# Attention queries reversed when they are transposed, and the position bias added by VectorE instead of by a matrix product per map

### What is the reference?

```python
# first kind, 8 heads: one map each (own block only, as SEQ == MOBA_BLOCK)
logits = jnp.einsum('hqd,hqtld->hqtl', qblk, k_sel) * scale
logits = logits + bias_ht[h_i[..., None], rel_bucket(dist)]
logits = jnp.where(mask, logits, NEG_INF)             # mask: dist >= 0
p = jax.nn.softmax(logits.reshape(H, Q_BLOCK, -1), axis=-1)
out = jnp.einsum('hqtl,hqtld->hqd', p, v_sel)
# second kind, 4 heads: two maps each
logits = jnp.einsum('bhmqd,bhmsd->bhmqs', qblk, kt) * scale
logits = jnp.where(dist >= 0, logits + bias[None, :, None], NEG_INF)
p = jax.nn.softmax(logits, axis=-1)
attn = p[:, :, 0] - lam * p[:, :, 1]
out = jnp.einsum('bhqs,bhsd->bhqd', attn, vt)
```

### Which lines change?

The queries' transposes multiply by the mirror matrix instead of the identity, so every score map comes out with its query rows reversed within each tile, as the bias lies. TensorE's bias product is gone; VectorE adds bank and bias into SBUF with one 128 x 384 instruction, which frees the bank, and takes the maxima from there. ScalarE's exponential works in place in SBUF and signals `maps_raised`. The transposes of the probabilities multiply by the mirror too, which puts the queries in order again. The row sums of the first kind's heads are also reversed: two small products with the mirror (`sums_turn`) turn them, and VectorE takes the reciprocal from PSUM. Two waits for the last map ahead of the probability copies are gone.

```diff
 def tensor_attention(k, pe):
+    pe.wait_ge(S["mirror_landed"], 16)
     for n in range(0, 2 * KD, 2):
...
-                mm = pe.e.transpose(k.bank[u.b][...], k.proj[:, t, cs], k.ident[:, :])
+                mm = pe.e.transpose(k.bank[u.b][...], k.proj[:, t, cs],
+                                    k.mirror[:, :] if n < KD else k.ident[:, :])
...
-    pe.wait_ge(S["bias_spread"], 32)
-    pe.wait_ge(S["mirror_landed"], 16)
...
-        pe.e.matmul(o[:, 0:3 * P], k.mirror[:, :], k.bias[:, head, :], start=True, stop=False, skip_group_check=True)
-        pe.e.matmul(o[:, 0:SEQ], q[:, P:SEQ], key, start=False, stop=False, skip_group_check=True)
-        pe.e.matmul(o[:, SEQ:SEQ + P], q[:, 0:P], key[:, 0:P], start=False, stop=True, skip_group_check=True).then_inc(
-            pe.up(k.filled[u.b]), 1)
+        pe.e.matmul(o[:, 0:SEQ], q[:, P:SEQ], key, start=True, stop=True)
+        pe.e.matmul(o[:, SEQ:SEQ + P], q[:, 0:P], key[:, 0:P], start=True, stop=True).then_inc(pe.up(k.filled[u.b]), 1)
...
         if h < A_HEADS:
-            pe.wait_ge(*k.uses["scores", m].emptied)
+            pe.wait_ge(S["maps_raised"], MAP_ORDER.index(m) + 1)
...
-            mm = pe.e.transpose(k.bank[u.b][...], k.scores[:, m, c * P:(c + 1) * P], k.ident[:, :])
+            mm = pe.e.transpose(k.bank[u.b][...], k.scores[:, m, c * P:(c + 1) * P], k.mirror[:, :])
         mm.then_inc(pe.up(k.filled[u.b]), 1)
+    u = k.use("sums_turn", 4 + len(HEAD_ORDER) % 4)
+    pe.wait_ge(k.emptied[u.b], u.n - 1)
+    for t in range(NT):
+        mm = pe.e.matmul(k.bank[u.b][:, t * A_HEADS:(t + 1) * A_HEADS], k.mirror[:, :], k.sums[:, t, 0:A_HEADS], start=True,
+                         stop=True)
+    mm.then_inc(pe.up(k.filled[u.b]), 1)
     tensor_mem_piece(k, pe, 12)

 def scalar_attention(k, act):
...
-            x = act.e.activation(k.scores[:, m, lo:hi], k.bank[u.b][:, lo:hi], ACT.Exp, bias=k.neg_max[:, t, m:m + 1],
+            x = act.e.activation(k.scores[:, m, lo:hi], k.scores[:, m, lo:hi], ACT.Exp, bias=k.neg_max[:, t, m:m + 1],
                                  accum_out=k.sums[:, t, m:m + 1])
-            x.then_inc(act.empties(u) if t == NT - 1 else act.step(), 1)
+            x.then_inc(act.up(S["maps_raised"]) if t == NT - 1 else act.step(), 1)
...
     for h in HEAD_ORDER[1::2]:
-        act.wait_ge(*k.uses["scores", MAP_ORDER[-1]].filled)

 def vector_attention(k, dve):
...
         dve.wait_ge(*u.filled)
+        dve.wait_ge(S["bias_spread"], 32)
+        dve.e.tensor_tensor(k.scores[:, m, :], k.bank[u.b][:, 0:3 * P], k.bias[:, head, :], ALU.add).then_inc(dve.empties(u), 1)
+        dve.own()
         for t in range(NT):
             lo, hi = k.span[t]
-            dve.e.tensor_reduce(k.neg_max[:, t, m:m + 1], k.bank[u.b][:, lo:hi], AX_X, ALU.max, negate=True).then_inc(
+            dve.e.tensor_reduce(k.neg_max[:, t, m:m + 1], k.scores[:, m, lo:hi], AX_X, ALU.max, negate=True).then_inc(
                 dve.up(S["maps_maxed"]), 1)
...
         if i == A_HEADS:
-            dve.wait_ge(*k.uses["scores", MAP_ORDER[A_HEADS - 1]].emptied)
+            dve.wait_ge(S["maps_raised"], A_HEADS)
...
     for h in HEAD_ORDER[0::2]:
-        dve.wait_ge(*k.uses["scores", MAP_ORDER[-1]].filled)
...
-    dve.wait_ge(*k.uses["scores", MAP_ORDER[-1]].emptied)
-    dve.e.reciprocal(sums[:, :, 0:A_HEADS], sums[:, :, 0:A_HEADS]).then_inc(dve.step(), 1)
+    u = k.uses["sums_turn"]
+    dve.wait_ge(*u.filled)
+    dve.e.reciprocal(sums[:, :, 0:A_HEADS], k.bank[u.b][:, 0:NT * A_HEADS].rearrange("p (t h) -> p t h", t=NT)).then_inc(
+        dve.empties(u), 1)
```

More of the change, by code:

```diff
@@ L861, in tensor_attention @@
                 cs = slice(QK_COLUMNS[n + m], QK_COLUMNS[n + m] + P)
-                mm = pe.e.transpose(k.bank[u.b][:, (2 * m + t) * P:(2 * m + t + 1) * P], k.proj[:, t, cs], k.ident[:, :])
+                mm = pe.e.transpose(k.bank[u.b][:, (2 * m + t) * P:(2 * m + t + 1) * P], k.proj[:, t, cs],
+                                    k.mirror[:, :] if n < KD else k.ident[:, :])
         mm.then_inc(pe.up(k.filled[u.b]), 1)
     tensor_mem_piece(k, pe, 0)
-    pe.wait_ge(S["bias_spread"], 32)
-    pe.wait_ge(S["mirror_landed"], 16)
     pe.wait_ge(*k.uses["qk_turn", 12].emptied)
@@ L869, in tensor_attention @@
     for i, m in enumerate(MAP_ORDER):
-        lo, head = 64 * (m % 2), m if m < A_HEADS else A_HEADS + (m - A_HEADS) // 2
+        lo = 64 * (m % 2)
         u = k.use(("scores", m), 4 + i % 4)
@@ L888, in tensor_attention @@
         for c in range(3):
-            mm = pe.e.transpose(k.bank[u.b][:, c * P:(c + 1) * P], k.scores[:, m, c * P:(c + 1) * P], k.ident[:, :])
+            mm = pe.e.transpose(k.bank[u.b][:, c * P:(c + 1) * P], k.scores[:, m, c * P:(c + 1) * P], k.mirror[:, :])
         mm.then_inc(pe.up(k.filled[u.b]), 1)
+    u = k.use("sums_turn", 4 + len(HEAD_ORDER) % 4)
[4 more added lines that the diff above has]
+    mm.then_inc(pe.up(k.filled[u.b]), 1)
     tensor_mem_piece(k, pe, 12)
@@ L1558, in scalar_attention @@
             scalar_mem_piece(k, act, i + 2)
-        u = k.uses["scores", m]
         act.wait_ge(S["maps_maxed"], 2 * i + 2)
@@ L2026, in vector_attention @@
     for i, m in enumerate(MAP_ORDER):
-        u = k.uses["scores", m]
+        u, head = k.uses["scores", m], m if m < A_HEADS else A_HEADS + (m - A_HEADS) // 2
         dve.wait_ge(*u.filled)
+        dve.wait_ge(S["bias_spread"], 32)
+        dve.e.tensor_tensor(k.scores[:, m, :], k.bank[u.b][:, 0:3 * P], k.bias[:, head, :], ALU.add).then_inc(dve.empties(u), 1)
+        dve.own()
         for t in range(NT):
             lo, hi = k.span[t]
-            dve.e.tensor_reduce(k.neg_max[:, t, m:m + 1], k.bank[u.b][:, lo:hi], AX_X, ALU.max, negate=True).then_inc(
+            dve.e.tensor_reduce(k.neg_max[:, t, m:m + 1], k.scores[:, m, lo:hi], AX_X, ALU.max, negate=True).then_inc(
                 dve.up(S["maps_maxed"]), 1)
```

### Where does the old version spend its time?

One profiled execution on the slowest core, in us unless ns is written; L12 is line 12 of the kernel. 1 busy time (PEld: TensorE's weight loads), 2 busy tenths in 40 slices (PEclk: granted clock), 3 DMA queues, 4 the chain that ended last, 5 costly groups with the idle time before them and its releaser, 6 DMA issues. The chain is left out here.

```text
span 1471.1 us, 19040 instructions
## 1 busy us (share of the span) xinstructions
PE 1354.0 (92%) x7557; PEld 816.0 (55%) x7558; DVE 480.8 (33%) x806; ACT 425.3 (29%) x733; POOL 30.0 (2%) x60
## 2 busy tenths in 40 slices
PE   6999988899999999899998868999999999999995
PEld 3576666766566676567776435544444444444442
DVE  3314534363323335533555215111221112122212
ACT  4334432343423334443452121011111111111111
POOL 1000000010000001000000010000000000000000
PEclk9999999999999999999999988799999999999998
DMA  8862323346886446355410391289999999999990
GB/s 298 281 218 110 114 87 114 114 172 225 277 284 204 177 158 213 129 186 192 169 76 1 115 381 50 115 346 382 399 392 390 375 383 394 392 396 392 391 389 30
DMA packets 112394, 349.81 MB, mean 238 GB/s; under 512 B 5293, under 2 KB 32419, under 8 KB 104016
## 3 DMA queue, kind: packets, MB, share of 16 engines
q1 hardware_dynamic: 109928, 343.91, 61.6%
q10 hardware_dynamic: 2408, 5.11, 0.9%
HBM read 347.93 MB, written 1.07 MB: 237 GB/s over the span
## 5 line engine op out<-in xcount | busy, mean ns | idle before, releaser
L772 PE MATMUL bank<-weights,act_t 128*128 128x512 f32 x336 | 157.1, 615 | 18.2 <-DVE act_t L1938 9.3
L772 PEld LDWEIGHTS bank<-weights,act_t 128*128 128x128 f32 x336 | 65.3, 198 | 89.3 <-issue 87.6
L1265 PE MATMUL bank<-weights,mem_t 128*32 128x512 f32 (+1 forms) x992 | 113.2, 594 | 0.0
L1265 PE MATMUL bank<-work,mem_t 128*32 128x512 f32 (+1 forms) x992 | 113.2, 594 | 0.0
L2477 DVE TENSOR_TENSOR result_low<-bank,result 128x512 fp32r<-128x512 f32 x64 | 44.3, 692 | 131.9 <-ACT result L1812 131.9
L2471 DVE SCALAR_TENSOR_TENSOR work<-work,small,bank 128x256 f32<-128x256 f32 x32 | 15.4, 481 | 213.0 <-ACT work L1789 213.0
L1976 DVE TENSOR_TENSOR weights_low<-weights,ffn_split_weights_high 128x1024 fp32r<-128x1024 f32 x58 | 68.1, 1220 | 39.9 <-ACT ffn_split_weights_high L1511 39.9
L1511 ACT ACTIVATE ffn_split_weights_high<-weights 128x1024 fp32r<-128x1024 f32 x58 | 58.0, 1049 | 52.7 <-DMA weights<-in_w_down 29.1
L1812 ACT ACTIVATE result<-bank 128x512 fp32r<-128x512 f32 x64 | 38.2, 597 | 109.3 <-PE bank L1280 109.3
L1265 PEld LDWEIGHTS bank<-weights,mem_t 128*32 128x32 f32 (+1 forms) x992 | 31.9, 111 | 67.1 <-issue 66.8
L1265 PEld LDWEIGHTS bank<-work,mem_t 128*32 128x32 f32 (+1 forms) x992 | 31.8, 111 | 67.2 <-issue 66.9
(11 more groups left out here) (392 smaller groups left out, 2339.9 us busy)
## 6 DMA issues: line engine op xcount, KB each, us to landing
work<-in_w_expert_gu SPq DMA_DIRECT2D x32, 2048.0 KB, 11.9
weights<-in_w_expert_gu SPq DMA_DIRECT2D x32, 2048.0 KB, 10.8
weights<-in_w_in SPq DMA_DIRECT2D x20, 2048.0 KB, 8.2
work<-in_w_expert_down SPq DMA_DIRECT2D x32, 1024.0 KB, 9.9
side_slot<-in_w_expert_down SPq DMA_DIRECT2D x32, 1024.0 KB, 7.3
side_slot<-in_w_ada SPq DMA_DIRECT2D x12, 2048.0 KB, 8.7
weights<-in_w_gate SPq DMA_DIRECT2D x11, 1024.0 KB, 5.5
weights<-in_w_up SPq DMA_DIRECT2D x11, 1024.0 KB, 8.1
```

Of the source, the lines that this page charges most:

```text
L772: mm = pe.e.matmul(k.bank[b][:, :], u.left[:, u.r0 + r, t * P:(t + 1) * P], k.slots[u.slot][:, r, :], start=u.start and r == 0, stop=u.sto ...
L1265: mm = e.matmul(k.bank[b][lo:hi, :], k.gathered[s][:, x, lo:hi], k.gu[s][:, own * k.KD + x, :], start=(x == 0), stop=(x == k.KD - 1))
```

### How long did it take before?

| what | us |
| --- | --- |
| median of 3 runs | 1474.03 (1472.63 to 1474.9) |
| the profiled execution's own time | 1472.86 |
| its span in the profile | 1471.1 |
| TensorE busy in the span | 1354.0 (92%) |
| VectorE busy in the span | 480.8 (33%) |
| ScalarE busy in the span | 425.3 (29%) |

### What did the forecast say?

The prediction took TensorE to bound the stage: ten products removed up to map 9 give 8.5 us, less 1.0 us for a longer stage end and 0.5 us for turned sums, so 7 us: 1467 us, between 1462 and 1471.5 us.

### Faster or slower?

New time over old: 0.9965, so close to no change.

The changed kernel takes 1467.84 us (median of 6 runs, 1466.78 to 1470.1) against 1473.55 us for the kernel before (6 runs, 1470.43 to 1474.9): a ratio of 0.9965 with a 95% interval of 0.9952 to 0.9978, so 5.7 us faster. The prediction was 1467 us.

What follows compares the result with a forecast made beforehand.

Steps and rivals of the forecast that it cites:

- TensorE bounds the stage up to the late maps: Attention stage, 117.6 to 176.7 us: TensorE has no gap and the other two engines wait for it.
- Each product removed gives 0.85 us, ten of them up to map 9 8.5 us: Score maps: each bias product holds TensorE 0.85 us; ten removed up to map 9 give 8.5 us, the last six nothing.
- The addition costs 0.55 us on VectorE, and from turn 9 on VectorE falls behind: VectorE's turns: 0.55 us per 128 x 384 addition; turn 11 grows to 3.8 us while TensorE's period falls to 3.6 us.
- From map 9 to the end of the transposes about 1 us longer, and 0.5 us for the turned sums: Stage end: transposes wait for VectorE's late additions and copies, about 1 us; turned sums add 0.5 us before mem piece 12.
- The gain reaches the end: Later stages wait for TensorE or for loads released by finished units, so the 7 us gain should reach the end.
- the case on the slow side: Late turns: addition plus wait cost VectorE 1.1 us, turns run at 4.4 us, TensorE's clock falls: 1475 us; slower, chance 0.04.

### Why the gain was 5.7 us

**The main cause.** The change takes the bias product out of a stretch where TensorE has no gap and the other engines wait for it. From the first mem piece to the first transpose of the probabilities TensorE took 48.68 us in place of 62.28 us: all sixteen products, 13.60 us. But from map 11's addition on the end of the stage hangs on VectorE: TensorE then waited for its additions, its clock fell, and from the first transpose to mem piece 12 it took 13.12 us in place of 5.29 us, 7.83 us more. What is left, 5.77 us, is the gain of the stage. Cut at map 9's scores, the part before fell from 42.95 to 35.55 us and the part behind rose from 24.62 to 26.25 us. Leaving out both product and addition gave 35.51 and 25.14 us, and 1463.24 us in all; putting the product back beside the addition gave 42.95 and 26.84 us, and 1476.93 us in all. So the product alone accounts for the first part, and the second hardly answers to it.

**Point by point.**

- *TensorE bounds the stage up to the late maps.* Right: no gap in 42.95 us before and none in 35.55 us after, up to map 9's scores, at a granted clock of 1.00 in both.
- *Each product removed gives 0.85 us, ten of them up to map 9 8.5 us.* The mechanism was right, the term too large: it measured 7.40 us. 0.85 us was read between two maps that follow each other at once (13 and 14). For maps 2 to 9, each behind a mem piece, the period fell from 4.47 to 3.84 us, 0.63 us (read at maps 9 to 11); maps 0 and 1 gave 2.32 us together (from mem piece 0 to mem piece 1 6.71 us before, 4.39 us after). Behind a piece the score product comes directly after it, and its weight load isn't ahead of it: in the changed kernel the score product of map 10 starts 0.33 us after the start of the last matmul of the piece, while the mirror product before started 0.23 us after it, and the score products 0.73 us later. Where two maps follow each other, the removal gave more than 0.85 us: maps 12 to 15 took 1.61 us together, against 6.65 us before, 1.26 us less for each.
- *The addition costs 0.55 us on VectorE, and from turn 9 on VectorE falls behind.* The cost was right, 0.556 us; the place was not. Turn 11 took 3.84 us, as forecast, but TensorE's period fell to 3.84 us only, not to the 3.6 us that 0.85 us per product gives, so VectorE stayed level and still stood idle for 1.14 us ahead of map 11's addition. Only from map 12 on, where no mem piece stands between the maps, do its turns follow each other without idle time. So twelve products counted, not ten: up to map 11's scores the stage gained 8.67 us (51.90 to 43.23 us), and from there to mem piece 12 it lost 2.90 us (15.67 to 18.57 us).
- *From map 9 to the end of the transposes about 1 us longer, and 0.5 us for the turned sums.* Right in size, in part by luck: 1.63 us in place of 1.5 us, with the turned sums among them, which held TensorE for 0.36 us up to mem piece 12. Part of the way there was another: the sum had no fall of the clock in it (only the case on the slow side had one). TensorE stood idle for 3.15 and 1.70 us ahead of two groups of transposes, its clock fell to the lower of its two levels, 1.2 GHz (0.50 from 168.0 to 173.5 us), and the last 24 transposes took 4.75 us, 0.20 us each, where 27 took 3.17 us before, 0.12 us each: about 1.9 us. By this estimate the part from map 9 on would not have grown at all at the upper level.
- *The gain reaches the end.* This step failed in part. The same 195 and 145 matmuls around the cross attention took 1.69 and 1.70 us longer than before, with a granted clock of 0.90 and 0.95 in place of 0.97 and 1.00. TensorE waits there for the normalization in both kernels (3.76 us ahead of its transposes), and how long its clock stays low behind that gap differs: in the kernel before the granted clock was 0.70 from 240 to 245 us and 1.00 from there on, in the changed one 0.67, 0.50 and 0.81 in three steps of 5 us from 230 to 245 us. The changed kernel with VectorE's last two splits moved had 52.06 and 34.30 us there, as before the change, and so had the kernel without product and addition (52.01 and 34.30 us); with the product put back beside the addition, or with mem piece 12 moved, they were as long as in the changed kernel (53.62 and 53.78 us, and 35.98 us in both). The Trainium skill ("TensorE: Matmul & The Clock Gate", Part 1) says that the window over which the clock's monitor watches TensorE is free-running, so that the count of slow matmuls varies with its phase; these stretches agree with that, but what made them longer in the changed kernel isn't shown by the runs here. The kernel before may have them longer in some executions too: its runs reach from 1470.38 us at a mean granted clock of 0.973 to 1476.22 us at 0.967, while all six runs of the changed kernel have 0.966 or 0.967; so part of the 5.7 us between the medians may hang on this.
- The total came out near the forecast because misses cancelled: 7.0 us of gain were forecast, 5.77 us measured in the stage, and 3.39 us lost behind it stand against 1.39 us of an earlier start of the profiled execution and 1.13 us in the other stretches (the median difference is 5.7 us, that of the two profiled spans 4.9 us).

**What is left open.** Filling the gap with 3.6 us of independent work shortened the stage by 2.62 us up to the first product with the values (the kernel took 1465.45 us, with runs that overlap those of the changed kernel), and taking two splits out of VectorE's late turns shortened it by 1.3 us (1465.12 us); both at once wasn't tried. Neither kept the clock up through the transposes.

### What carries over to other kernels?

When work moves from the engine that bounds a stage to another, count the gain only as far as the second engine still waits for the first, and look for the turn from which the second engine's turns are longer than the first's period: what was removed behind it here gave nothing. Read the price of a removed matmul between the neighbours that it really has: behind a long piece of other work it gave 0.63 us, among maps that follow each other over 1.2 us. A gap opened on TensorE had a second price here, the slower matmuls behind it (0.20 us each for 0.12 us).

### What did the runs show of the hardware?

- Without the 128-row product between them, the score products of two maps that follow each other run side by side. They use 64 rows each, one map the lower and one the upper half: the score products of two maps took 0.76 us together (160.21 to 160.97 us, where those of the next two maps begin), while in the kernel before the score products of one map held TensorE for 0.84 us (172.59 to 173.43 us). The Trainium skill ("TensorEngine Tiling (Array Packing)", Key Properties) says that different tiles of the array can do weight loads and matmuls in parallel; the trace agrees.
- The exponential reading SBUF took 403 and 494 ns (128 and 256 columns), reading PSUM 367 and 466 ns. The row maxima took the same from both: 286 and 409 ns, against 288 and 413 ns.
